# Hand-loaded activation tables, an earlier gate sigmoid, and a modulation product moved to GpSimd in a hybrid decoder layer

## What was changed

The ScalarE programs of the stages (the mLSTM's once, ahead of its gates) now begin with a named table set, loaded by hand, so that no table is loaded automatically any more. The sigmoid of `mo` is applied when the indexer stage copies those columns of the projection from PSUM, and the mLSTM only multiplies by the norm's gain. The clearing of `ys` moves from attention to latents. The second part of the modulation product leaves latents and TensorE: under attention, GpSimd scales each 128x512 slice of `ada_w` by its column of `silu(c)` and adds it to a partial sum; twice in each head (after query blocks 10 and 14) TensorE multiplies the partial sum by a matrix of ones to add up its 128 partitions, and ScalarE copies one row out and stores it.

```diff
+LN_EXP="natural_log_exp_and_others"
+SQRT_SET="sqrt_and_others"
+SIGMOID_SET="sigmoid_and_others"
...
 # modulation, mLSTM gates, latents, attention, out_projection, combine:
+            nc.scalar.preload_act_table_set(LN_EXP)
 # in_projection:
+            nc.scalar.preload_act_table_set(SQRT_SET)
 # indexer, experts:
+            nc.scalar.preload_act_table_set(SIGMOID_SET)
...
 # mlstm, ScalarE
-                def sigmoid():
-                    act.wait_ge(z_loaded[j], per_slot(c, j, 48, 48))
-                    if not isinstance(c, int) or c>=2: act.wait_ge(y_ready, c)
-                    nc.scalar.activation(sg[:, j%2], zo[:, j], ACT.Sigmoid).then_inc(sg_ready, 1)
...
 # mlstm, VectorE
                 def gain():
-                    dve.wait_ge(sg_ready, c+1)
-                    nc.vector.tensor_tensor(sg[:, j%2], sg[:, j%2], gbc[:], ALU.mult).then_inc(sg_scaled, 1)
+                    dve.wait_ge(z_loaded[j], per_slot(c, j, 48, 48))
+                    nc.vector.tensor_tensor(sg[:, j%2], zo[:, j], gbc[:], ALU.mult).then_inc(sg_scaled, 1)
...
 # latents, GpSimd
+            yst=ys.rearrange("(t p) d -> t p d", p=128)
+            clear_from=2*S//128
+            n_tiles=yst.shape[0]
+            pool.memset(zero[:], 0.0).then_inc(zero_made, 1)
+            pool.wait_ge(zero_made, 1)
+            with pool.Fori(clear_from, n_tiles) as t:
+                pool.dma_start(yst[t].rearrange("p (r n) -> p r n", n=512),
+                        zero[:].rearrange("p (o n) -> p o n", o=1).to_broadcast([128, D//512,
+                        512])).then_inc(cleared, 16)
+            pool.wait_ge(cleared, 16*(n_tiles-clear_from))
 # latents, SyncE
-                    sp.wait_ge(mod_ready, g*2+j+1)
-                    sp.dma_start(aw[:, j], ada_v[:, :, bass.ds(g*(2*MB)+(M0+j)*MB, MB)]).then_inc(ada_loaded[j], 16)
-                    sp.dma_start(ab[:, j], ada_b[:, bass.ds(g*(2*MB)+(M0+j)*MB, MB)]).then_inc(ada_loaded[j], 16)
 # latents, TensorE
-                    pe.wait_ge(ada_loaded[j], g*32+32)
-                    pe.wait_ge(mod_ready, g*2+j+1)
-                    for k in range(KD):
-                        t=nc.tensor.matmul(ps[0:1, 4*j+2], s_col[:, k:k+1], aw[:, j, k], start=(k==0), stop=(k==KD-1))
-                    t.then_inc(mod_acc, 1)
 # latents, VectorE
-                    dve.wait_ge(mod_acc, g*2+j+1)
-                    dve.wait_ge(mod_stored[j], g*16+16)
-                    nc.vector.tensor_tensor(mrow[:, j], ps[0:1, 4*j+2], ab[:, j], ALU.add).then_inc(mod_ready, 1)
...
 # indexer, ScalarE
-                    nc.scalar.copy(stage[:, j], ps[:, Z_BANK+j, 0:ZN2]).then_inc(z_copied, 1)
+                    c0=ZA+cb*ZN2
+                    lo, hi=(min(max(c-c0, 0), ZN2) for c in (Z_MO, Z_MI))
+                    if lo: m=nc.scalar.copy(stage[:, j, 0:lo], ps[:, Z_BANK+j, 0:lo])
+                    if hi>lo: m=nc.scalar.activation(stage[:, j, lo:hi], ps[:, Z_BANK+j, lo:hi], ACT.Sigmoid)
+                    if hi>lo and ZN2>hi: m=nc.scalar.copy(stage[:, j, hi:ZN2], ps[:, Z_BANK+j, hi:ZN2])
+                    m.then_inc(z_copied, 1)
...
 # attention, GpSimd (the clearing of ys is gone from here)
+        AK=2
+        M0=2*D//MB
+        NM=6*D//MB-M0
+        aw=sb("ada_w_ring", [128, 2, AK, MB])
+        macc=sb("mod_partial", [128, 2, MB])
+        MOD_AT=(10, 14)
...
+            pool.memset(ones[:], 1.0).then_inc(ones_made, 1)
+            pool.sem_inc(partial_used, 2)
+            def load(m, c):
+                pool.dma_start(aw[:, c%2], ada_v[:, c*AK:(c+1)*AK, (M0+m)*MB:(M0+m+1)*MB]).then_inc(aw_loaded[c%2], 16)
+            for m in range(NM):
+                i, r=divmod(m, 2)
+                pool.wait_ge(partial_used, m+1)
+                pool.memset(macc[:, r], 0.0).then_inc(seeded, 1)
+                load(m, 0)
+                load(m, 1)
+                pool.wait_ge(seeded, m+1)
+                pool.dma_start(macc[0:1, r], ada_b[:, (M0+m)*MB:(M0+m+1)*MB]).then_inc(ab_loaded[r], 16)
+                for c in range(KD//AK):
+                    pool.wait_ge(aw_loaded[c%2], m*(16*KD//AK//2)+(c//2+1)*16)
+                    for q in range(AK):
+                        k=c*AK+q
+                        pool.tensor_scalar(aw[:, c%2, q], aw[:, c%2, q], s_col[:, k:k+1], None,
+                                ALU.mult).then_inc(scaled, 1)
+                    if c==0: pool.wait_ge(ab_loaded[r], i*16+16)
+                    for q in range(AK):
+                        k=c*AK+q
+                        pool.wait_ge(scaled, m*KD+(k+1))
+                        if k: pool.wait_ge(summed, m*KD+k)
+                        pool.tensor_tensor(macc[:, r], macc[:, r], aw[:, c%2, q], ALU.add).then_inc(summed, 1)
+                    if c+2<KD//AK:
+                        pool.wait_ge(summed, m*KD+(c+1)*AK)
+                        load(m, c+2)
+                pool.wait_ge(summed, m*KD+KD)
+                pool.sem_inc(partial, 1)
 # attention, TensorE
+                pe.wait_ge(mod_copied, H*2+1)
...
+                def mod_sum(H, r):
+                    if r==0: pe.wait_ge(proj_copied, H*PC+2*PC+1)
+                    pe.wait_ge(partial, H*2+r+1)
+                    pe.wait_ge(mod_copied, H*2+r+1)
+                    nc.tensor.matmul(ps[:, PJ], ones[:], macc[:, r], start=True, stop=True).then_inc(partial_used, 1)
...
                     if b<PC: project(b, 1-j, H*PC+(b+PC))
+                    if b in MOD_AT: mod_sum(H, MOD_AT.index(b))
 # attention, ScalarE
                     if b<PC: copy_projected(b, 1-j, H*PC+(b+PC))
+                    if b in MOD_AT:
+                        r=MOD_AT.index(b)
+                        act.wait_ge(partial_used, H*2+r+3)
+                        act.wait_ge(mod_stored[r], H*16+16)
+                        nc.scalar.copy(mrow[:, r], ps[0:1, PJ]).then_inc(mod_copied, 1)
+                        act.wait_ge(mod_copied, H*2+r+2)
+                        act.dma_start(mod[:, bass.ds(H*(2*MB)+(M0+r)*MB, MB)], mrow[:, r]).then_inc(mod_stored[r], 16)
```

More of the change, by code:

```diff
@@ L509, in mlstm @@
         state_used=sem("state_used")
-        sg_ready=sem("sigmoid_ready")
         r_ready=sem("r_ready")
@@ L513, in mlstm @@
         rs_ready=sem("rs_ready")
-        sg_scaled=sem("sigmoid_scaled")
+        sg_scaled=sem("gate_scaled")
         f_ready=sem("f_ready")
@@ L643, in root @@
                     nc.scalar.activation(ss[:], ss[:], ACT.Exp, scale=-0.5).then_inc(rs_ready, 1)
-                return sigmoid, absolute, squares, root
+                return absolute, squares, root
             def main(c, j, more, lagging):
-                sigmoid, absolute, squares, root=tail(c-1, (j-1)%ZS) if lagging else [lambda: None]*4
-                sigmoid()
+                absolute, squares, root=tail(c-1, (j-1)%ZS) if lagging else [lambda: None]*3
                 if more: ahead_q(c+1, (j+1)%ZS)
@@ L763, in dsa, with latents @@
             wi=ictx.enter_context(nc.sbuf_tensor("w_idx", [128, TT, NIH], F32))
-            latents(nc, zt, z, cq_g, ckv_g, cqT, ckvT, kiT, wi, ident, s_col, ada_w, ada_b, mod)
+            latents(nc, zt, z, cq_g, ckv_g, cqT, ckvT, kiT, wi, ident, ys)
             indexer(nc, w_qidx, cqT, kiT, wi, bias, h_tiles, w_in, zt)
[L766 to L773, removed]
+        attention(nc, w_uq, w_uk, w_uv, cqT, ckvT, bias, ident, yt, s_col, ada_w, ada_b, mod)
+def latents(nc, zt, z, cq_g, ckv_g, cqT, ckvT, kiT, wi, ident, ys):
     NL=QR+KR
@@ L784, in latents @@
         eps=sb("eps", [128, 1])
[L785 to L791, removed]
+        zero=sb("zero", [128, 512])
+        zero_made=sem("zero_made")
+        cleared=sem("ys_cleared")
         grow=sb("gain_rows", [Q_TILES+KV_TILES, 128])
@@ L850, in _ @@
         def _(act):
+            nc.scalar.preload_act_table_set(LN_EXP)
             act.sem_inc(act_copied, 1)
             act.sem_inc(rs_ready, 1)
-            for j in range(2): act.sem_inc(mod_stored[j], 16)
             act.wait_ge(made, 3)
@@ L873, in _ @@
                     t.then_inc(act_copied, 1)
-                    act.wait_ge(mod_ready, g*2+j+1+2)
-                    act.dma_start(mod[:, bass.ds(g*(2*MB)+(M0+j)*MB, MB)], mrow[:, j]).then_inc(mod_stored[j], 16)
-            for j in range(2): act.wait_ge(mod_stored[j], 16*TT//2+16)
         @block.vector
@@ L880, in _ @@
             dve.sem_inc(xn_ready, 1)
-            dve.sem_inc(mod_ready, 2)
             dve.wait_ge(gturned, 1)
@@ L1092, in _, with attention @@
                         ALU.mult).then_inc(biased, 1)
-def attention(nc, w_uq, w_uk, w_uv, cqT, ckvT, bias, ident, yt, ys):
+def attention(nc, w_uq, w_uk, w_uv, cqT, ckvT, bias, ident, yt, s_col, ada_w, ada_b, mod):
     SCALE=float(HD)**-0.5
@@ L1118, in attention @@
         rinv=sb("row_inv", [128, 2])
-        zero=sb("zero", [128, 512])
-        zero_made=sem("zero_made")
-        cleared=sem("ys_cleared")
+        AK=2
[3 more added lines that the diff above has]
+        macc=sb("mod_partial", [128, 2, MB])
```

(22 more changed lines are left out.)

## The computation

```python
c_act = jax.nn.silu(c)
mod = (c_act @ ada_w[l] + ada_b[l])[:, None, :]          # 2048 -> 6*2048
sh1, sc1, g1, sh2, sc2, g2 = jnp.split(mod, 6, axis=-1)
h = rmsnorm(x, mix_norm_g[l]) * (1 + sc1) + sh1
z = h @ w_in[l]
cq, ckv, k_idx, w_idx, mq, mk, mv, mo, mi, mf = jnp.split(z, split_pts, axis=-1)
att = dsa_attention(rmsnorm(cq, cq_norm_g[l]), rmsnorm(ckv, ckv_norm_g[l]), k_idx, w_idx, ...)
hm = mlstm(mq, mk, mv, mi + mlstm_i_b[l], mf + mlstm_f_b[l])
hm = rmsnorm(hm, mlstm_norm_g[l]).reshape(B, S, MLSTM_WIDTH) * jax.nn.sigmoid(mo)
y = jnp.concatenate([att, hm], axis=-1) @ w_out[l]
x = x + g1 * y
h2 = rmsnorm(x, ffn_norm_g[l]) * (1 + sc2) + sh2
x = x + g2 * grouped_moe(h2, router_w, router_b, w_gate_up[l], w_down[l])
return rmsnorm(x, final_norm_g)
```

## Baseline

| what | value |
|---|---|
| time, median of 3 | 7050.15 us (7048.76 to 7050.23) |
| profiled execution, its own time | 7051.45 us |
| its span | 7049.8 us |
| PE busy | 6274.9 us (89%) |
| DVE busy | 2714.3 us (39%) |
| ACT busy | 1421.4 us (20%) |
| POOL busy | 140.0 us (2%) |
| ACT_TABLE_LOAD in latents | L865 x16, L868 x16, 20.5 us each line; L860 x8, 10.3 us |
| ACT_TABLE_LOAD in mLSTM chunks | L629, L641, L643, x16 and 20.5 us each line |
| ACT_TABLE_LOAD in output projection | L1535, L1537, x16 and 20.5 us each line |
| ACT_TABLE_LOAD in combination | L2043, L2045, x16 and 20.5 us each line |
| first and last start of `ada_w` matmuls in latents | 570.5 and 829.6 us |
| start of the clearing of `ys`, in attention | 2547.0 us |

### Profiler output for the unedited kernel

One profiled execution on the slowest core, in us unless ns is written; L12 is line 12 of the kernel. 1 busy time (PEld: TensorE's weight loads), 2 busy tenths in 40 slices (PEclk: granted clock), 3 DMA queues, 4 the chain that ended last, 5 costly groups with the idle time before them and its releaser, 6 DMA issues. The chain is left out here.

```text
span 7049.8 us, 74335 instructions
## 1 busy us (share of the span) xinstructions
PE 6274.9 (89%) x23923; PEld 3056.4 (43%) x23923; DVE 2714.3 (39%) x4540; ACT 1421.4 (20%) x2838; POOL 140.0 (2%) x211
## 2 busy tenths in 40 slices
PE   7998979899999999999776999994799999999950
PEld 2552244445545446656564455552233333333320
DVE  1301288898999944434443111112111111111115
ACT  1302311111111113323364222221011111011115
POOL 0000000000000000000000000001000000000001
PEclk9999989999999999999877999996899999999975
DMA  6517713223323250000035111110766556886657
GB/s 242 165 51 241 256 61 108 100 80 110 106 96 103 87 179 16 14 16 14 13 131 192 60 71 71 65 59 27 307 262 251 195 220 247 331 330 260 261 223 284
DMA packets 335565, 1041.49 MB, mean 148 GB/s; under 512 B 31016, under 2 KB 132238, under 8 KB 280238
## 3 DMA queue, kind: packets, MB, share of 16 engines
q1 hardware_dynamic: 300752, 889.89, 34.3%
q0 software_dynamic: 17248, 98.62, 3.8%
q10 hardware_dynamic: 17280, 49.92, 2.1%
HBM read 858.28 MB, written 180.05 MB: 147 GB/s over the span
## 5 line engine op out<-in xcount | busy, mean ns | idle before, releaser
L1015 PE MATMUL idx_ps<-idx_w_in_ring,idx_hT_tiles 128*128 128x440 f32 x3584 | 1325.5, 532 | 0.0
L1898 PE MATMUL ex_ps<-ex_w_gate_up,ex_xT 128*64 128x512 f32 x5248 | 1147.9, 595 | 6.2 <-DMA ex_w_gate_up<-in_w_gate_up_dram 3.9
L1015 PEld LDWEIGHTS idx_ps<-idx_w_in_ring,idx_hT_tiles 128*128 128x128 f32 x3584 | 679.9, 190 | 637.9 <-issue 637.9
L1500 PE MATMUL op_ps<-op_w_out,op_yT 128*128 128x512 f32 x2048 | 909.2, 600 | 9.6 <-issue 7.7
L1898 PEld LDWEIGHTS ex_ps<-ex_w_gate_up,ex_xT 128*64 128x64 f32 x5248 | 369.9, 137 | 725.9 <-issue 708.6
L1086 DVE MAX8 idx_max<-idx_isc 128x8 f32<-128x384 f32 (+13 forms) x448 | 639.7, 1428 | 68.0 <-DVE idx_isc L1078 4.7
L1089 DVE MATCH_REPLACE8 idx_isc<-idx_max,idx_isc 128x384 f32<-128x384 f32 (+13 forms) x448 | 631.2, 1409 | 0.0
L1500 PEld LDWEIGHTS op_ps<-op_w_out,op_yT 128*128 128x128 f32 x2048 | 386.7, 193 | 463.5 <-issue 461.4
L1914 PE MATMUL ex_ps<-ex_w_down,ex_actT 128*64 128x512 f32 x2624 | 581.4, 596 | 4.3 <-issue 4.3
L1974 DVE TENSOR_TENSOR ex_gate_sig<-ex_ps,ex_sigmoid 128x256 f32<-128x256 f32 x82 | 34.8, 424 | 1098.1 <-ACT ex_sigmoid L1943 1098.1
L307 PE MATMUL in_acc<-in_w_in_ring,in_hT 128*128 128x420 f32 x1024 | 365.9, 519 | 3.0 <-DMA in_w_in_ring<-in_w_in_dram 3.0
(11 more groups left out here) (298 smaller groups left out, 5082.3 us busy)
## 6 DMA issues: line engine op xcount, KB each, us to landing
ex_w_gate_up<-in_w_gate_up_dram SPq DMA_DIRECT2D x256, 1024.0 KB, 11.7
ex_w_down<-in_w_down_dram SPq DMA_DIRECT2D x128, 1024.0 KB, 8.1
idx_hT_tiles<-h_tiles SPq DMA_DIRECT2D x114, 1024.0 KB, 5.3
lat_ada_w_ring<-in_ada_w_dram SPq DMA_DIRECT2D x16, 4096.0 KB
ys<-ex_y ACTq DMA_DIRECT2D x164, 256.0 KB, 6.2
mod_ada_w_ring<-in_ada_w_dram SPq DMA_DIRECT2D x8, 4096.0 KB, 24.3
idx_w_in_ring<-in_w_in_dram SPq DMA_DIRECT2D x7, 3520.0 KB, 14.5
z<-idx_z_stage SPq DMA_DIRECT2D x112, 220.0 KB, 5.3
```

Of the source, the lines that this page charges most:

```text
L1015: t=nc.tensor.matmul(ps[:, Z_BANK+j, 0:ZN2], hT[:, j, k], wz[:, cb%2, k], start=(k==0), stop=(k==KD-1))
L1500: m=nc.tensor.matmul(ps[:, n], yT[:, j, k], w[:, k, n*512:(n+1)*512], start=(k==0), stop=(k==KD-1))
L1898: m=nc.tensor.matmul(ps[g*64:(g+1)*64, GU].rearrange("p (u c) -> p u c", u=2), xT[:, j, k, h*64:(h+1)*64], w[:, :, g], start=(k==0), stop= ...
```

## Forecast, written ahead of the run

Each stage was bounded by its own limit: latents by a serial chain, mLSTM by ScalarE, combination by DMA, attention by TensorE. Terms -155 - 60 - 4 - 28 + 20 = -227 us gave 6823, stated as 6830 us, range 6765 to 6920.

## Timing with the edit

Run time went down by 3.9%.

The changed kernel takes 6771.79 us (median of 4 runs, 6769.14 to 6786.11) against 7050.19 us; the ratio is 0.9609 with a 95% interval of 0.9592 to 0.9626. The profiled spans are 6770.6 and 7049.8 us.

What follows compares the result with a forecast made beforehand.

Steps and rivals of the forecast that it cites:

- Latents would fall by 155 us to 120: Latents stage: modulation product and 64 MB leave; serial chain of 16 tiles, about 6 us each, beside clearing: 155 less.
- In the mLSTM ScalarE is the serial engine: mLSTM chunks: three table loads and a sigmoid for each of 16 chunks make 78 us; 60 counted, VectorE having about 9 a chunk.
- The mLSTM's gates give 4 more: mLSTM gates: 4 us less, beside the 60 counted for the chunks.
- Of the combination's 40 us on the chain 28 would be had: Combination: two table loads a tile on the chain, 40 us; DMA at 0.80 over 223 us allows about 178, so 28 counted.
- Output projection gives nothing: Output projection: its table loads hide behind TensorE, so no gain.
- GpSimd needs 40 to 55 us for a block against 59 of attention, and just fits: Attention: GpSimd's 16 scalings of 0.6 us, 16 additions of 1.1 and 8 loads per block fit within attention's 59 us.
- Attention pays 20 us: Attention: 16 extra 128x512 matmuls and copies cost about 12 us on busy TensorE; with a little more waiting, 20.
- The strongest way to end slower: Attention: GpSimd's passes, contending with VectorE, exceed 75 us a block; attention 1200 us or more, time 7080 us; slower 0.03.

## Review

### Why the prediction was right, and where it was not

The measured 278 us have two causes of about the same size. Hand-loading the tables, with nothing else changed, took the kernel to 6922.24 us, 133 less than the kernel before (7054.93 beside it): the mLSTM's chunks gave 76.2 of this, the combination 43.4. Moving the second modulation product out of latents, with nothing else changed but the place of the clearing, took it to 6949.2 us, 106 less: latents fell from 281.6 to 151.8 us, as 229 us of TensorE matmuls and 64 MB of loads left them, the experts' stage gave 24.2, and attention took back 43.1.

The other 40 us need both. With the product gone and the tables loaded by hand, latents take 111.2 us, another 40.6 less, while the tables alone leave them at 278.1. So latents are the largest single gain, 170.4 us. The sigmoid's earlier place gave nothing: 7052.06 us with it alone against 7056.0, and 6923.32 us with it and the tables against 6922.24 with the tables.

The forecast was 6830 us with 6765 to 6920 as its range, by a sum of -227 us; the kernel took 6771.79 us. Direction and range held; the sum was 52 us too small, and one of its mechanisms was wrong. In part the total came near by luck: attention cost 23 us more than forecast, and the experts' stage, which the sum did not have, gave 22.7.

- *Latents would fall by 155 us to 120, a serial chain of about 6 us a tile.* The serial chain is right: the stage, counted as 275 us before, was 281.6 there and is 111.2 us now, and its tiles follow each other in 5.4 to 5.8 us once the clearing has ended. Beside the clearing every second tile takes 8.4 to 9.5. The forecast gave the whole fall to the product; 40.6 us of it need the hand-loaded tables as well.
- *In the mLSTM ScalarE is the serial engine, so its three table loads and the sigmoid count, 60 of 78 us.* This step failed. The stage gave 78.5 us, and that this is the total of those four is chance. With the sigmoid moved and nothing else, ScalarE's busy time fell by 37 us and the stage did not get shorter (288.0 us; 281.4 and 287.5 with the code of before). With tables loaded by hand and the sigmoid kept, with two loads for each chunk around it, the stage fell to 205.2 us, as far as with the sigmoid gone too (200.4 to 210.6). So ScalarE's total does not count. What counts are the two automatic loads between the sum of squares and the next chunk's exponentials, 2.57 us a chunk: at nearly the same granted clock a chunk took 14.6 to 15.0 us with them (0.88 and 0.89) and 12.2 and 12.3 without (0.86). For 16 chunks this is 41 us. The rest, about 37 us by this estimate, came with TensorE's granted clock: 0.72 over the stage before, 0.92 after, with stretches at a steady 1.00 (2.4 GHz). Before, nine chunks took 17.1 to 17.7 us at 0.61 to 0.71. Without the two loads a chunk took mostly 11.0 to 11.6 us at 1.00, and 14.0 to 16.4 in the eight cases at 0.65 to 0.79, over four kernels and with the last two chunks left out. The clock over the stage was 0.88 to 0.93 in each kernel without those two loads and 0.70 to 0.72 in the three kernels with them. No run changed the clock alone, so that the shorter chain is what raised it is inferred.
- *The mLSTM's gates give 4 more.* They gave 2.1 us.
- *Of the combination's 40 us on the chain 28 would be had, because DMA cannot go far below 178 us.* The bound was right, the term mis-sized: the stage went from 222.2 to 178.5 us, 43.7 less, with DMA at 0.92 and 383 GB/s. Of its 36 loads of 1.283 us, 46 us together, one is left, so nearly all of their time counted.
- *Output projection gives nothing.* It fell by 7.0 us, and by 2 to 5 us in every other kernel, also in the one with the sigmoid's move alone (3.3), where its loads are as before; no cause was isolated.
- *GpSimd needs 40 to 55 us for a block against 59 of attention, and just fits.* It fitted, but at 58 us, over the upper end of the estimate. A scaling took 1.563 us, where 0.6 was assumed after a memset of that size, and an addition 1.263 where 1.1 was, for which the forecast names no row. The memset was a poor stand-in. The tightest partial sum was ready 7 us ahead of its use, and GpSimd's 16 blocks take 925 us where attention without the product took 924.3: little less of attention, and GpSimd would be its limit.
- *Attention pays 20 us.* It paid 43.0. With all of GpSimd's passes and loads and no sums it was 4.4 us longer, about 3 of which the end of the stage waited for GpSimd; the 16 sums over partitions cost the other 39, 2.4 us each. The mis-sized term is theirs: the forecast counted 12 us for them and a little waiting. Each is two TensorE passes of 0.592 us and a ScalarE copy of 0.570 us, and the next block's exponentials waited 10.5 us in all for those copies. How the rest divides was only read from the trace: TensorE's transposes waited 18.7 us for exponentials instead of 8.6.
- *The strongest way to end slower was contention of GpSimd with VectorE.* It did not occur: VectorE's masking took 0.610 us an instruction with GpSimd busy and 0.609 in the kernel before, where GpSimd is busy for 15 us of that stage, and all of VectorE's work in attention 380.3 us against 379.3. The Trainium skill, in "SBUF — State Buffer", section "Who interferes with whom", says that a VectorE instruction with at most one SBUF input outside the modes that use both ports does not contend with GpSimd. The masking reads its scores from PSUM and its bias from SBUF, and the trace agrees.
- *Missing from the sum: the experts' stage, 22.7 us shorter, though only the place of its one table load was changed in it.* The changed kernel has 11 SyncE instructions fewer ahead of it. With 11 instructions without effect put back, the stage took 1923.7 us again and fetched 121 instruction packets of 8 KB on queue q14 where the changed kernel fetched 6. In all eight kernels the stage took 1899.5 to 1901.0 us with 6 such packets, or 1923.6 to 1926.2 with 120 or 121. So the place of SyncE's code decides the 22.7 us. That the fetching is what takes them was not tested, and why it depends on the place of the code in this way stays open.

On the loads themselves: a table load took 1.283 us in every row. One started at 3677.86 us, 0.02 us after the instruction ahead of it had ended, and its logarithm at 3679.15, 0.01 us after the load. The Trainium skill, in "ScalarE: Activation LUTs", section "What ACT_TABLE_LOAD costs", has the same 1283 ns and adds about 1380 ns of draining for each switch. In this trace no such gap is to be seen on either side of a load, and the measurement decides. That page's section "Table sets: the hidden batching unit" lists `natural_log_exp_and_others` as holding both exponential and logarithm. This agrees: with that set loaded once, logarithm and exponential follow each other without a load, where the automatic placement loaded a set for each.

### What to carry to other kernels

A load or an operation that leaves an engine is worth what it cost on the chain and not what it was busy for: 37 us of ScalarE moved away gave nothing, and 76 us came when two loads of 1.28 us a chunk left one place on the chain, though two were put in another. Where two parts of a change share a stage, cost them together, since a wait hidden behind one shows when the other goes. In a tight loop read the granted clock beside the chain, as here a shorter chain came with a faster TensorE.

### What the runs showed of the hardware that was not expected

- The mLSTM's loop ran at different granted clocks with the same 768 matmuls: they were busy for 200 us at 0.72 and for 151 us at 0.92. Within the kernel before, a chunk took 17.1 to 17.7 us at 0.61 to 0.71, and 14.6 to 15.0 at 0.88 and 0.89.
- GpSimd's scaling by a column (one tensor input, 1.563 us for 128x512) is slower than its addition of two tensors (1.263 us). Over 256 of each the shortest and longest differ by 0.02 and 0.03 us. VectorE scaled a tile of that size, from SBUF to SBUF, in 0.49 us in the same kernel.
- Eleven instructions more in SyncE's program, in another stage, cost 22.7 us in the experts' stage, where 121 instruction packets were fetched instead of 6.
